# Scan stage: two panels as three products, a sine product kept in PSUM, angle tables ahead of the loop

### What does this kernel compute?

```python
h = rms_norm(x, g_mix)
proj = h @ w_in                       # 256 x 1024 by 1024 x 5060
u_ssm, q, k, v, qi, ki, wi, qm, gates = jnp.split(proj, offs, axis=-1)
km, vm = jnp.split(rms_norm(mem, g_mem) @ w_mem_kv, 2, axis=-1)
...
def s5_branch(u, lam_re, lam_im, log_dt, b_re, b_im, c_re, c_im, d_skip, w_glu):
    lam_bar = jnp.exp(lam * dt)
    b_bar = ((lam_bar - 1.0) / lam)[..., None] * b
    bu = jnp.einsum('bsgh,gph->bsgp', uf.astype(jnp.complex64), b_bar)
    a = jnp.broadcast_to(lam_bar, (1, seq) + lam_bar.shape)
    _, states = lax.associative_scan(_ssm_combine, (a, bu), axis=1)
    y = jnp.real(jnp.einsum('bsgp,ghp->bsgh', states, c))
    y = y + d_skip.astype(F32).reshape(SSM_GROUPS, SSM_GROUP) * uf
    y = jax.nn.gelu(y.reshape(bsz, seq, SSM_WIDTH))
    y = y * jax.nn.sigmoid(y @ w_glu.astype(F32))
    return y.astype(u.dtype)
...
g_s, g_d, g_m = jnp.split(jax.nn.sigmoid(gates), N_BRANCHES, axis=-1)
merged = g_s * (y_ssm @ w_up_ssm) + g_d * (y_dsa @ w_up_dsa) + g_m * (y_mem @ w_up_mem)
```

### Which lines change?

The query and memory query panels (q, qm) join the gate panels: they come by casting and adding transfers and are computed as three FP32R products instead of raw F32 ones. A unit needs two transfers of GpSimd's queue where it had one of SyncE's. More of these transfers are issued inside GpSimd's tile loop, each at a fixed tile, and the casting buffers get an explicit order. The sine product goes back into the PSUM bank that it read, so the add and the subtract have one operand in PSUM, and the bank is freed after the subtract. Two of the three angle tables that VectorE made in the loop are made ahead of it; ScalarE's tables and negations move accordingly. One of the panel pieces that TensorE does additionally moves from tile 9 to tile 13.

```diff
@@ -57,10 +57,11 @@
 IN1 = dict(u=(0, 512), q=(512, 512), kvi=(1024, 452), qm=(1476, 512), gate=(1988, 3072))
 SCAN_PANELS = ("km", "vm", "kvi", "q", "qm")
 SCAN_PIECES = [(n, kh, t) for n in SCAN_PANELS for kh in range(2) for t in range(2)]
-PIECES_WAITING = {1: 2, 5: 1, 9: 1}
+PIECES_WAITING = {1: 2, 5: 1, 13: 1}
 PRE_SPLIT = [(("wo", c), kh) for c in range(2) for kh in range(2)]
-CAST_UNITS = [(("gate", c), kh) for c in range(6) for kh in range(2)]
+CAST_UNITS = ([(n, kh) for n in ("q", "qm") for kh in range(2)] + [(("gate", c), kh) for c in range(6) for kh in range(2)])
 CAST_SLOTS = 5
+CAST_SLOT = [0, 1, 2, 3, 4, 0, 1, 2, 3, 4, 0, 1, 2, 3, 0, 1]
 IN2 = dict(qa=(0, 512), kva=(512, 256), qb=(768, 512), kb=(1280, 512), vb=(1792, 1024),
            rb=(2816, 1024), glr=(3840, 16), ga=(3856, 1024), gb=(4880, 1024))
 
@@ -122,6 +123,11 @@
         _, per, start = self.open.pop()
         assert self.n - start == per, ("steps in a trip", self.n - start, per)
         self.n = start + per * trips
+
+
+def cast_before(j):
+    same = [i for i in range(j) if CAST_SLOT[i] == CAST_SLOT[j]]
+    return len(same), same[-1] if same else None
 
 
 def gather_of(q):
@@ -602,7 +608,6 @@
         bsc = area(o_scan, 2, SSM_TILES, 32)
         y_g = area(o_scan, 4, SEQ)
         sc_a = xn[:, 0, 0:512].rearrange("p (a b) -> p a b", b=SEQ)
-        sc_b = xn[:, 0, 512:1024].rearrange("p (a b) -> p a b", b=SEQ)
 
         o = base1
         gates1 = area(o + 4096, NT, 6, 512)
@@ -819,7 +824,7 @@
 
             def cast_halves(self, name):
 
-                slot = CAST_UNITS.index(name) % CAST_SLOTS
+                slot = CAST_SLOT[CAST_UNITS.index(name)]
                 hi = [*(w_hi[:, i] for i in range(RAW)), w_lo[:, RAW - 1], a_hi[:, :, :].rearrange("p k s -> p (k s)")][slot]
                 return [v[:, 0:2048].rearrange("p (k n) -> p k n", n=512) for v in (hi, pre_raw[self.pre_slot(name)][1])]
 
@@ -1131,9 +1136,22 @@
                 lhs, name = m_full if n in ("km", "vm") else a_full, (n, kh)
                 if kh == 0:
                     bank((n, t))
+                w, b, dst = unit_shape[name][1], E.pre_view(name), ps[:, bank_of[(n, t)], :]
+                if name in CAST_UNITS:
+                    if t == 0:
+                        pe.wait_ge(gate_rows_rest, 16)
+                        pe.wait_ge(rest_loaded[E.pre_slot(name)], E.pre_loads(name))
+                    hi_, lo_ = E.cast_halves(name)
+                    for k in range(4):
+                        at = (slice(None), 4 * kh + k, slice(t * P, t * P + P))
+                        m = split_products(dst[:, 0:w], g_hi[at], g_lo[at], hi_[:, k, :], lo_[:, k, :], kh == k == 0, kh == 1 and k == 3)
+                    if t == 1:
+                        unit_done()
+                    if kh == 1:
+                        fill(m, (n, t))
+                    return
                 if t == 0:
                     raw_unit(name)
-                w, b, dst = unit_shape[name][1], E.pre_view(name), ps[:, bank_of[(n, t)], :]
                 if n == "km":
                     pe.wait_ge(done["turned"], nth("turned", ("mem", kh, t)))
                 for k in range(4):
@@ -1888,7 +1906,7 @@
                 n0 = units.at[name][0]
                 hi_, lo_ = E.cast_halves(name)
                 j = CAST_UNITS.index(name)
-                act.wait_ge(cast_loaded[j % CAST_SLOTS], j // CAST_SLOTS * 16 + 16)
+                act.wait_ge(cast_loaded[CAST_SLOT[j]], cast_before(j)[0] * 16 + 16)
                 act.wait_ge(unit_used, n0 + 1 - PRE_RAW)
                 act.activation(lo_, hi_.bitcast(F32), ACT.Copy, scale=-1.0).then_inc(negated, 1)
 
@@ -1985,15 +2003,20 @@
                 for t in range(2):
                     copy_out((n, t), (n, t), dst[:, t, 0:w], lambda p_: p_[:, 0:w],
                              scale=r_of["mem" if n in ("km", "vm") else "x"][:, t:t + 1])
-                if i in (1, 2):
-                    tables(1 + i)
+                if i == 0:
+                    tables(2)
+                    minus(("q", 0))
                 if i == 1:
                     act.wait_ge(unit_used, E.unit_value(("vm", 1)) + 1)
                     act.wait_ge(done["turned"], nth("turned", ("x", 1, 1)))
                     act.activation(g_hi, a_full[:, :, :], ACT.Copy).then_inc(done["gate_rows"], 1)
                     act.wait_ge(done["gate_rows"], nth("gate_rows", "hi"))
                     act.activation(g_lo[:, :, :], g_hi.bitcast(F32), ACT.Copy, scale=-1.0).then_inc(gate_rows_negated, 1)
+                    minus(("q", 1))
+                    minus(("qm", 0))
                 if i == 2:
+                    minus(("qm", 1))
+                    tables(3)
                     minus((("gate", 0), 0))
                 if i == 3:
                     minus((("gate", 0), 1))
@@ -2562,6 +2585,7 @@
             tt(par[:, 5], par[:, 5], par[:, 0], ALU.mult).then_inc(done["ssm_vec"], 1)
             dve.wait_ge(done["ssm_vec"], nth("ssm_vec", 1))
 
+            angles(1)
             dve.wait_ge(bank_filled[bank_of[("rrow", "x")]], fills(("rrow", "x")))
             dve.tensor_copy(rrow1, psum(("rrow", "x"))[:, 0:SEQ]).then_inc(bank_freed[bank_of[("rrow", "x")]], 1)
             dve.wait_ge(bank_freed[bank_of[("rrow", "x")]], fills(("rrow", "x")))
@@ -2572,6 +2596,7 @@
                     .then_inc(bank_freed[bank_of[("uT", h)]], 1)
                 dve.wait_ge(bank_freed[bank_of[("uT", h)]], fills(("uT", h)))
                 dve.sem_inc(done["u_rows"], 1)
+            angles(2)
             turned_full("mem", m_full)
             dve.wait_ge(pos_loaded, 32)
             dve.tensor_copy(pos_row, pos_row_i).then_inc(vector_step, 1)
@@ -2596,8 +2621,8 @@
 
             dve.wait_ge(done["rstd"], nth("rstd", "mem"))
             for T in range(SSM_TILES):
-                if T % 4 == 1 and T < 12:
-                    angles(1 + T // 4)
+                if T == 5:
+                    angles(3)
                 if T % 4 == 0:
                     dve.wait_ge(done["trig"], nth("trig", T // 4))
 
@@ -2606,12 +2631,12 @@
                 cosb, sinb = (x_[:, T:T + 1, :].broadcast_to([P, 2, SEQ]) for x_ in (cos_t, sin_t))
                 tt(sc_a, v, cosb, ALU.mult).then_inc(vector_step, 1)
                 dve.wait_ge(vector_step, step.next())
-                tt(sc_b, v, sinb, ALU.mult).then_inc(bank_freed[bank_of[("bu", T)]], 1)
+                tt(v, v, sinb, ALU.mult).then_inc(vector_step, 1)
+                dve.wait_ge(vector_step, step.next())
+                tt(sc_a[:, 0], sc_a[:, 0], v[:, 1], ALU.add).then_inc(vector_step, 1)
+                dve.wait_ge(vector_step, step.next())
+                tt(sc_a[:, 1], sc_a[:, 1], v[:, 0], ALU.subtract).then_inc(bank_freed[bank_of[("bu", T)]], 1)
                 dve.wait_ge(bank_freed[bank_of[("bu", T)]], fills(("bu", T)))
-                tt(sc_a[:, 0], sc_a[:, 0], sc_b[:, 1], ALU.add).then_inc(vector_step, 1)
-                dve.wait_ge(vector_step, step.next())
-                tt(sc_a[:, 1], sc_a[:, 1], sc_b[:, 0], ALU.subtract).then_inc(vector_step, 1)
-                dve.wait_ge(vector_step, step.next())
                 if T >= 2:
                     dve.wait_ge(done["rotated"], nth("rotated", T - 2))
                 r_ = par[:, 9, T:T + 1].broadcast_to([P, SEQ])
@@ -3579,9 +3604,9 @@
 
             def cast_load(j):
 
-                name, slot = CAST_UNITS[j], j % CAST_SLOTS
-                if j >= CAST_SLOTS:
-                    pool.wait_ge(unit_used, units.at[CAST_UNITS[j - CAST_SLOTS]][0] + 1)
+                name, slot = CAST_UNITS[j], CAST_SLOT[j]
+                if cast_before(j)[0]:
+                    pool.wait_ge(unit_used, units.at[CAST_UNITS[cast_before(j)[1]]][0] + 1)
                 pool.dma_start(E.cast_halves(name)[0], unit_source(name, {})).then_inc(cast_loaded[slot], 16)
 
             def add_raw(j):
@@ -3591,16 +3616,33 @@
                 pool.dma_start(E.cast_halves(name)[1], unit_source(name, {}), accum_op=ALU.add)\
                     .then_inc(rest_loaded[E.pre_slot(name)], 16)
 
-            for j in range(CAST_SLOTS - 1):
+            for j in range(4):
                 cast_load(j)
 
             for T in range(SSM_TILES):
-                if T == 9:
+                if T == 4:
+                    add_raw(0)
+                if T == 7:
                     pool.wait_ge(gate_rows_negated, 1)
                     pool.dma_start(g_lo[:, :, :].rearrange("p k s -> p (k s)"), a_full[:, :, :].rearrange("p k s -> p (k s)"), accum_op=ALU.add)\
                         .then_inc(gate_rows_rest, 16)
-                if T in (13, 14):
-                    add_raw(T - 13)
+                if T == 8:
+                    add_raw(1)
+                if T == 9:
+                    add_raw(2)
+                if T == 10:
+                    pool.wait_ge(gate_rows_rest, 16)
+                    pool.wait_ge(unit_used, E.unit_value(("kvi", 1)) + 1)
+                    cast_load(4)
```

(18 more changed lines are left out.)

### Where does the old version spend its time?

One profiled execution on the slowest core, in us unless ns is written; L12 is line 12 of the kernel. 1 busy time (PEld: TensorE's weight loads), 2 busy tenths in 40 slices (PEclk: granted clock), 3 DMA queues, 4 the chain that ended last, 5 costly groups with the idle time before them and its releaser, 6 DMA issues.

```text
span 1985.1 us, 29944 instructions
## 1 busy us (share of the span) xinstructions
PE 1859.6 (94%) x12352; PEld 1417.9 (71%) x12352; DVE 1149.7 (58%) x1487; ACT 825.9 (42%) x1018; POOL 83.8 (4%) x72
## 2 busy tenths in 40 slices
PE   6999999877877778999999999999999999999998
PEld 5457757544444445788888788888888888788887
DVE  5998347533334335555688386455555688385554
ACT  4336522222222213533457555333534467555331
POOL 2552000000000000000000000000000000000000
PEclk9999999999889899999999999999999999999999
DMA  9369759999999998645445264555645445364552
GB/s 317 105 137 268 213 178 371 420 420 420 420 420 419 420 421 340 212 168 202 160 151 178 98 213 165 195 176 179 218 160 203 163 155 170 106 212 158 203 170 106
DMA packets 166920, 467.03 MB, mean 235 GB/s; under 512 B 9808, under 2 KB 21328, under 8 KB 142080
## 3 DMA queue, kind: packets, MB, share of 16 engines
q1 hardware_dynamic: 152144, 435.07, 59.3%
q0 software_dynamic: 13024, 26.81, 6.1%
q10 hardware_dynamic: 1616, 3.24, 0.5%
HBM read 557.36 MB, written 1.05 MB: 281 GB/s over the span
## 4 chain that ended last, share of the span: by engine, by line
PE 71%; DMA 18%; DVE 7%; ACT 2%; issue 1%; POOL 0%; SPq 0%; DVEq 0%; ACTq 0%
PE ps L1042 21%; PE ps L1052 18%; PE ps L1051 18%; DMA ring<-in_w_down 13%; DMA ring<-in_w_up 3%; PE ps L1212 3%; PE ps L1573 2%; PE ps L1554 2%; PE ps L1180 1%; PE ps L1181 1%; DVE xn L2613 1%; PE ps L1523 1%; DMA raw_r<-in_w_in 1%; DVE W L2618 1%; DVE W L2620 1%
## 5 line engine op out<-in xcount | busy, mean ns | idle before, releaser
L2412 DVE TENSOR_TENSOR w_lo<-raw,w_hi 128x2048 fp32r<-128x2048 f32 x152 | 333.7, 2208 | 126.1 <-ACT w_hi L1876 118.7
L1052 PE MATMUL ps<-w_hi,a_lo 128*128 128x512 f32 (+1 forms) x992 | 375.3, 378 | 0.0
L1876 ACT ACTIVATE w_hi<-raw 128x2048 fp32r<-128x2048 f32 x152 | 279.7, 1849 | 225.3 <-PE ps L1042 192.7
L1042 PE MATMUL ps<-w_hi,a_hi 128*128 128x512 f32 (+1 forms) x928 | 354.1, 382 | 0.2 <-DVEq L2452 0.2
L1051 PE MATMUL ps<-w_lo,a_hi 128*128 128x512 f32 (+1 forms) x912 | 343.3, 376 | 0.0
L1554 PE MATMUL ps<-ring,W 128*32 128x256 f32 x3008 | 186.0, 395 | 54.8 <-DMA ring<-in_w_up 53.6
L1052 PEld LDWEIGHTS ps<-w_hi,a_lo 128*128 128x128 f32 x992 | 187.0, 189 | 35.0
L1042 PEld LDWEIGHTS ps<-w_hi,a_hi 128*128 128x128 f32 x928 | 174.7, 188 | 33.6 <-issue 2.7
L1051 PEld LDWEIGHTS ps<-w_lo,a_hi 128*128 128x128 f32 x912 | 171.8, 188 | 30.4 <-issue 0.2
L1554 PEld LDWEIGHTS ps<-ring,W 128*32 128x32 f32 x3008 | 94.2, 112 | 133.4 <-DMA ring<-in_w_up 64.5
L2412 DVE TENSOR_TENSOR y_lo<-raw,y_hi 128x2048 fp32r<-128x2048 f32 x50 | 114.6, 2292 | 48.5 <-ACT y_hi L1876 45.6
(11 more groups left out here) (470 smaller groups left out, 2845.9 us busy)
## 6 DMA issues: line engine op xcount, KB each, us to landing
ring<-in_w_gate SPq DMA_DIRECT2D x94, 1024.0 KB, 22.0
ring<-in_w_up SPq DMA_DIRECT2D x94, 1024.0 KB, 26.1
ring<-in_w_down SPq DMA_DIRECT2D x94, 1024.0 KB, 21.2
raw<-in_w_in SPq DMA_DIRECT2D x50, 1024.0 KB, 5.1
raw<-in_ffn_w_up SPq DMA_DIRECT2D x44, 1024.0 KB, 5.2
raw<-in_ffn_w_gate SPq DMA_DIRECT2D x42, 1024.0 KB, 5.1
raw<-in_ffn_w_down SPq DMA_DIRECT2D x40, 1024.0 KB, 6.0
raw<-in_w_out SPq DMA_DIRECT2D x10, 1024.0 KB, 5.0
```

What stands on the lines that cost most here:

```text
L1042: return released(pe.matmul(dst, a, b, skip_group_check=True, **kw))
L1052: return pe.matmul(dst, a_l, b_h, start=False, stop=final, skip_group_check=True)
L1876: act.activation(E.hi_view(name, ahead), E.raw_view(name, ahead), ACT.Copy).then_inc(hi_split, 1)
L2412: tt(E.lo_view(name, ahead), E.raw_view(name, ahead), E.hi_view(name, ahead).bitcast(F32), ALU.subtract)\
```

### How fast was the old version?

| | before |
|---|---|
| time, median of three runs (lowest to highest) | 1988.81 us (1986.87 to 1991.74) |
| profiled execution, its own time | 1986.93 us |
| its span | 1985.1 us |
| TensorE busy in the span (weight loads) | 1859.6 us, 94% (1417.9 us) |
| VectorE busy | 1149.7 us, 58% |
| ScalarE busy | 825.9 us, 42% |
| GpSimd busy | 83.8 us, 4% |
| GpSimd's (software) DMA queue | 13024 packets, 26.81 MB, 6.1% of 16 engines' span |

### What was expected?

VectorE and TensorE tie in the scan; with VectorE relieved, TensorE sets the end. The terms -6.7 us (panels), +2 (tables ahead) and -3 (behind the scan) sum to about -8 us: 1981 us, range 1970 to 1991.

### What happened to the run time?

About level: a run takes 0.27% more time than it did.

| | before | after |
|---|---|---|
| time, median (lowest to highest), 9 runs each | 1989.16 us (1986.87 to 1991.74) | 1994.37 us (1992.80 to 1997.13) |
| ratio after to before, 95% interval | | 1.0027 (1.0019 to 1.0036) |
| span of the profiled execution | 1985.1 us | 1992.3 us |
| GpSimd's DMA queue, MB | 26.81 | 35.20 |

Further down the medians are of all executions, and the ratios of those in the fast state: they leave out one of 6969.71 us (angle tables back in the loop) and one of 8059.60 us (the kernel before), without which the two medians would be 1994.99 and 1988.1 us.

A forecast was written before the change was run, and what follows sets the result against it.

The forecast's parts named there:

- the credit of 3 us behind the scan: Gate panels behind the scan: GpSimd's products and gate transfers come some 8 us sooner, against one more cast load; 3 us gained.
- one more cast left over: Gate transfers behind the scan: one more cast load left over, set against GpSimd's some 8 us sooner within the 3 us.
- TensorE set the end of the scan: Scan stretch, about 41 to 130 us: VectorE gets nearly 20 us of relief, but TensorE, without slack, now sets the end.
- 6.7 us saved on the eight pieces of the two panels: Query and memory query panels in the scan: a piece takes 2.72 us instead of 3.56, so eight save 6.7 us.
- The charge of 2 us for tables ahead of the scan: Ahead of the scan: two angle tables run while GpSimd forms the scan's input weights, on the path; 2 us lost.
- VectorE's relief: Scan loop: subtract from 0.97 to about 0.45 us, 8 us in 16 tiles, less at the add; tables about 10 us.
- The way to a slower end that the prediction named: GpSimd's tile loop: waits for negated rests or freed units hold products, VectorE and read-outs; some 10 us lost; slower 0.16.

### Why was the prediction wrong?

It forecast 1981 us, a gain of 8 us; the changed kernel took 1994.37 us, 1.0027 (1.0019 to 1.0036) of the time before.

**The main cause.** The query and memory query panels took the four casting buffers that had been filled ahead of the scan with the weights of gate panels 0 and 1. Gate panel 1's two casting transfers were issued between 32 and 36 us in the kernel before; with the change they are issued at 116.23 and 130.87 us, and its first adding transfer, issued at 132.40 us behind the second of them and one more cast, was waited for until 146.20 us. TensorE, which had left the scan's panels 2.4 us ahead (127.49 against 129.90 us), stood still for 4.0 us there, ran on at the lower clock, and was 3.0 us behind at the index scores, which come after gate panel 1's first half. In the kernel before the same adding transfer was issued later, at 134.66 us, with no cast of the gates between, and TensorE did not wait for it. Runs show it from both sides: with the bytes of just these two casts taken away the changed kernel took 1989.88 us, and the kernel before with all its bytes and just these two casts made late took 1992.65 us where it takes 1988.14 us. The load that q and qm put on the queue is not it: without the 4 MB of their adding transfers the changed kernel took 1993.58 us, and TensorE's wait stayed at 3.99 us. With the two panels raw again, and the other two parts of the change kept, the time was 1988.88 us, 1.0003 (0.9993 to 1.0013) of the time before, so those parts cost nothing that the runs resolve.

**A second cause of like size.** The change gives the last two casting transfers (gate panel 5) buffers 0 and 1, where the cyclic order of the kernel before would have given 4 and 0. So the first of them waits until TensorE has used the first half of gate panel 3 and not the second half of gate panel 2. GpSimd stood 10.6 us for it, ScalarE's negation stood for the transfer, and TensorE's second attention scores stood 5.4 us for ScalarE, where 2.0 us had been. With the cyclic buffers alone the changed kernel took 1991.06 us. With these buffers and without the bytes of gate panel 1's casts it took 1986.15 us, 0.9991 (0.9981 to 1.0001) of the time before.

**The step that failed** is the credit of 3 us behind the scan: the prediction took GpSimd's products and its transfers for the gates to come some 8 us sooner, against one more cast left over. GpSimd's tile loop did end sooner, by 3.8 us (130.56 us in place of 134.37), but what counts is how many gate units are in the buffers then. It was four casts landed long before; with the change the third landed at 129.91 us, after gate panel 0 had begun (127.49 us), and the fourth was yet to be issued. The one cast left over, taken for a small price, was the wait itself. Together with the buffers' order the term was worth not -3 us but +9.2 us: from 2.4 us ahead at gate panel 0 to 6.8 us behind at the load of the output weights w_out, behind the branches.

**What was right: TensorE set the end of the scan.** The forecast was 6.7 us saved on the eight pieces of the two panels, as three products each. From the first km product to the first of gate panel 0 it was 90.5 us before and 84.5 us with the change, 6.0 us less. GpSimd's first product of a tile, which had stood 32.0 us in 16 tiles for VectorE and 2.9 us for TensorE's read-outs, stood 11.8 and 19.0 us for them. A step that is right in its stretch says nothing about the end as long as the next stretch is fed by something else.

**The charge of 2 us for tables ahead of the scan** was too small, and it did not matter as long as the gates' transfers set the pace behind the scan. GpSimd's six products there reach from 25.12 to 35.70 us, and from 25.06 to 32.17 us before, and the scan began 3.6 us late. With the tables back in the loop the scan began 4.7 us sooner and the kernel took 1995.26 us, no less than with the change.

**VectorE's relief** was put at 8 us at the subtract and less at the add. These two instructions did fall, by 8.8 and 4.2 us, together from 26.4 to 13.4 us in 16 tiles, and the two scans behind them rose from 22.2 to 36.1 us. The scan now begins while GpSimd multiplies, and it reads two operands from SBUF as the add did. The Trainium skill, on the page "SBUF — State Buffer" under "Who interferes with whom", states that a VectorE instruction with two SBUF inputs contends with a GpSimd instruction that reads SBUF, and one with at most one SBUF input outside the two-port modes does not. The traces agree: the add and subtract with one operand in PSUM took 0.42 us each on average, and the second scan took 1.35 us where it had taken 0.69. In the kernel before no scan ran beside a product of GpSimd.

**The way to a slower end that the prediction named** was not the one. It said that waits inside GpSimd's tile loop would hold VectorE and TensorE's read-outs. Inside the scan TensorE's panels were held in one place, by 1.4 us, for a copy of ScalarE's; the loss lies behind the scan.

**What stays open.** The two casts were cut in bytes where they stand, not issued early, since the change leaves no buffer free for them; a sixth buffer was not tried. So a kernel that is repaired and whole was not measured. Whether the 2 us by which the kernel without these bytes is below the one before are real is not settled, the interval ends at 1.0001. And whether the late start of the scan would cost something once both causes are gone was not run.

### What carries over to other kernels?

When a stage's weights are made ready ahead of time, count the units that lie ready in buffers at the moment that the stage begins, before and after a change; here an engine that arrived 2.4 us sooner gained nothing, because the change had taken the buffers of its next operands. Follow each buffer's next user as well: moving one unit's buffer by one place made a transfer wait for a later product, an in-order engine for the transfer, and TensorE for that engine. And when a collision between two engines is taken away at one instruction, look at those that slide into its place: here the sum of the four instructions stayed (48.6 us before, 49.5 us after), so take the sum of the whole tile and not of the instruction.

### What was not expected of the hardware?

Adding transfers ran at about half the rate of casting ones. The DMA view of the changed kernel from 92 to 130 us (GB/s in 40 slices of 0.95 us) shows it: about 205 while the adding transfers issued at 92.47 and 97.08 us ran, and 370 to 400 while the casting ones issued at 101.83 and 105.93 us did, by their order and their size of 1 MB each.

```profile
GB/s 0 0 45 93 190 209 209 207 207 194 207 211 207 205 257 373 397 403 401 347 80 22 75 196 207 207 213 198 198 207 207 211 207 319 401 366 369 382 300 267
```

TensorE's granted clock fell after short waits: after 4.0 us of idle time at 146 us the mean granted clock of the stretch from 140 to 150 us was 0.72, the products that were 0.23 us apart before came 0.43 us apart, which is the level of 1.2 in place of 2.4 GHz, and the wait of 5.4 us at the second scores nearly doubled the 2.00 us of the products behind it. Such a wait costs more than its own length. But its length alone does not tell: in the run without the bytes of gate panel 1's casts the products behind a wait of 2.89 us ran 0.23 us apart, at full clock, and with the cyclic buffers alone the 16 products took 3.15 us behind a wait of 1.96 us, where the kernel before had 2.00 us behind 1.97 us.
